# Gated feed-forward stages: the norm's per-token factor moved from the input to DVE's reading of PSUM

### Which function is being tuned?

```python
def rms_norm(t, g):
    tf = t.astype(jnp.float32)
    y = tf * lax.rsqrt(jnp.mean(tf * tf, axis=-1, keepdims=True) + NORM_EPS)
    return (y * g).astype(t.dtype)

def swiglu(h, w_in, w_out):
    gate, up = jnp.split(h @ w_in, 2, axis=-1)
    return (jax.nn.silu(gate) * up) @ w_out
...
        x = x + 0.5 * swiglu(rms_norm(x, ffn1_norm[l]), ffn1_w_in[l], ffn1_w_out[l]).astype(x.dtype)
```

### What does the change do?

TensorE now multiplies the weights with x times the norm's weights, split into hi and lo by ScalarE and DVE without the root. DVE computes the squares and adds the eight groups, and TensorE sums them with one product by ones, which stands behind the first pair of slabs. ScalarE makes the root after it has rounded the first two slabs and before it rounds the third. DVE multiplies gate and up by the per-token factor when it reads them from PSUM; silu then works in SBUF, and the product of both reads SBUF alone. In each slab TensorE starts when the hi part is there: the first 128 output features take all products with the hi part first and those with the lo part last. The 128 later ones follow in the same order. The matmuls that kept TensorE busy at the head are gone. In the first stage of a layer the norm's weights are loaded into a tile of their own, ahead of the slabs. Some semaphores that nothing waited for are dropped in other stages (cut at the end).

```diff
--- before.py
+++ after.py
@@ -368,6 +368,17 @@
         pe.wait_ge(self.lo_ready, i + 1)
         return self.hi[i % self.PLACES], self.lo[i % self.PLACES]
 
+    def next_rounded(self, pe):
+
+        i = self.K.eaten - self.n0
+        self.K.eaten += 1
+        pe.wait_ge(self.hi_ready, i + 1)
+        return self.view((self.hi[i % self.PLACES], self.lo[i % self.PLACES]))
+
+    def wait_rest(self, pe):
+
+        pe.wait_ge(self.lo_ready, self.K.eaten - self.n0)
+
     def next_view(self, pe, groups=KD, cols=HALF):
         return self.view(self.next_slab(pe), groups, cols)
 
@@ -401,6 +412,22 @@
         for k in range(kd):
             last = product3(pe, bank[:, i * cols:(i + 1) * cols], [p[:, k, tt * P:(tt + 1) * P] for p in act],
                             [p[:, k, 0:cols] for p in w], k == 0, k == kd - 1)
+    return last
+
+
+def feature_major_late(pe, split, bank, w, act, first=None):
+
+    for j in range(2):
+        out, col = bank[:, j * T:(j + 1) * T], slice(j * P, (j + 1) * P)
+        for k in range(KD):
+            if first is not None and j == 0:
+                first(k)
+            pe.matmul(out, w[0][:, k, col], act[0][:, k, :], start=(k == 0), stop=False)
+            pe.matmul(out, w[0][:, k, col], act[1][:, k, :], start=False, stop=False)
+        if j == 0:
+            split.wait_rest(pe)
+        for k in range(KD):
+            last = pe.matmul(out, w[1][:, k, col], act[0][:, k, :], start=False, stop=(k == KD - 1))
     return last
 
 
@@ -513,6 +540,55 @@
             K.slab_done(last)
 
 
+class LateNorm:
+
+
+
+
+
+    def __init__(self, K, ctx, tag, x, gain, parts, bank):
+        self.K, self.x, self.gain, self.parts, self.bank = K, x, gain, parts, bank
+        self.rstd = K.sb("rstd", [P, T], ctx=ctx)
+        self.squared, self.summed = K.sem(tag + "_squared"), K.sem(tag + "_summed")
+        self.rstd_ready = K.sem(tag + "_rstd_ready")
+
+    def act_parts(self, act):
+        for k in range(KD):
+            last = act.activation(self.parts.hi[:, k, :], self.x[:, k, :], ACT.Copy, scale=self.gain[:, k:k + 1])
+            if k % 2:
+                last.then_inc(self.parts.hi_ready, 1)
+
+    def act_root(self, act):
+        K = self.K
+        act.wait_ge(self.summed, 1)
+        K.act_own.after(act, act.activation(self.rstd[:, :], self.bank[:, 0:T], ACT.Ln, bias=K.c("eps"), scale=1.0 / D))
+        act.activation(self.rstd[:, :], self.rstd[:, :], ACT.Exp, scale=-0.5).then_inc(self.rstd_ready, 1)
+
+    def dve_parts(self, dve):
+        for k in range(KD):
+            if k % 2 == 0:
+                dve.wait_ge(self.parts.hi_ready, k // 2 + 1)
+            last = dve.scalar_tensor_tensor(self.parts.lo[:, k, :], self.x[:, k, :], self.gain[:, k:k + 1],
+                                            self.parts.hi[:, k, :].bitcast(F32), ALU.mult, ALU.subtract)
+            if k % 2:
+                last.then_inc(self.parts.lo_ready, 1)
+
+    def dve_squares(self, dve):
+
+        sq, own = self.K.h, self.K.dve_own
+        own.after(dve, dve.tensor_tensor(sq[:, :, :], self.x[:, :, :], self.x[:, :, :], ALU.mult))
+        for n in (4, 2):
+            own.after(dve, dve.tensor_tensor(sq[:, 0:n, :], sq[:, 0:n, :], sq[:, n:2 * n, :], ALU.add))
+        dve.tensor_tensor(sq[:, 0, :], sq[:, 0, :], sq[:, 1, :], ALU.add).then_inc(self.squared, 1)
+
+    def pe(self, pe):
+        pe.wait_ge(self.squared, 1)
+        pe.matmul(self.bank[:, 0:T], self.K.c("ones"), self.K.h[:, 0, :], start=True, stop=True).then_inc(self.summed, 1)
+
+    def all_tokens(self, n):
+        return self.rstd[:, :].unsqueeze(1).to_broadcast([P, n, T])
+
+
 def ffn_stage(K, tag, gain, l=None):
 
     nc = K.nc
@@ -520,18 +596,21 @@
     N = FK // 2
     with ExitStack() as ctx:
         hidden = Parts(K, ctx, tag + "_hidden", FK)
-        whole_hidden = K.sb("hidden", [P, 2, 2 * T], ctx=ctx)
-        gate = K.sb("gate", [P, 2, 2 * T], ctx=ctx)
+        whole_hidden = K.sb("hidden", [P, 2, 2, T], ctx=ctx)
+        gate = K.sb("gate", [P, 2, 2, T], ctx=ctx)
+        up = K.sb("up", [P, 2, T], ctx=ctx)
         parts = Parts(K, ctx, tag + "_h", KD)
-        norm = Norm(K, ctx, tag, K.x, K.h, gain, K.bank[4], parts=parts)
+        norm = LateNorm(K, ctx, tag, K.x, gain, parts, K.bank[5])
         split = Split(K, ctx, tag, n0, FK + 12)
         params = None if l is None else LayerParams(K, ctx, l)
-        silu_ready, product_ready = K.sem(tag + "_silu_ready"), K.sem(tag + "_product_ready")
-        x_updated = K.sem(tag + "_x_updated")
-        flat = lambda x: x.rearrange("p a t -> p (a t)")
+        gate_ready, silu_ready = K.sem(tag + "_gate_ready"), K.sem(tag + "_silu_ready")
+        product_ready, x_updated = K.sem(tag + "_product_ready"), K.sem(tag + "_x_updated")
+        pair = lambda b: K.bank[b][:, :].rearrange("p (a t) -> p a t", a=2)
         with nc.Block(no_gpsimd_drain=True) as block:
             @block.sync
             def _(sync):
+                if params is not None:
+                    params.sync_first(sync)
                 K.load_slabs(sync, n0 + RING)
                 if params is not None:
                     params.sync(sync)
@@ -543,34 +622,36 @@
 
             @block.scalar
             def _(act):
-                norm.act(act, between=lambda: split.act(act, 2))
+                if params is not None:
+                    act.wait_ge(params.first_ready, 1)
+                norm.act_parts(act)
+                split.act(act, 2)
+                norm.act_root(act)
                 for i in range(N):
                     split.act(act, 2 * i + 4)
-                    K.wait_slabs(act, n0 + 2 * i + 1)
-                    if i >= 2:
-                        act.wait_ge(product_ready, i - 1)
-                    act.activation(gate[:, i % 2, :], K.bank[2 * (i % 2)][:, :], ACT.Silu).then_inc(silu_ready, 1)
+                    act.wait_ge(gate_ready, i + 1)
+                    act.activation(gate[:, i % 2, :, :], gate[:, i % 2, :, :], ACT.Silu).then_inc(silu_ready, 1)
                     split.act(act, 2 * i + 5)
                     act.wait_ge(product_ready, i + 1)
-                    act.copy(flat(hidden.hi[:, pair_of(i), :]), whole_hidden[:, i % 2, :]).then_inc(hidden.hi_ready, 1)
+                    hidden.act(act, pair_of(i), whole_hidden[:, i % 2, :, :])
                 split.act(act, FK + 12)
 
             @block.tensor
             def _(pe):
-                norm.pe(pe)
                 if params is not None:
                     params.pe_first(pe)
-                keep_busy(K, pe, K.bank[5], 4)
                 for i in range(N):
                     if i == 2 and params is not None:
                         params.pe_rest(pe)
                     for part in range(2):
-                        w = split.next_view(pe)
+                        w = split.next_rounded(pe)
                         if i >= 2:
                             pe.wait_ge(product_ready, i - 1)
-                        K.slab_done(feature_major3(pe, K.bank[2 * (i % 2) + part], w, (parts.hi, parts.lo), KD, HALF,
-                                                   first=(lambda k: pe.wait_ge(parts.lo_ready, k // 2 + 1))
-                                                   if i == part == 0 else None))
+                        K.slab_done(feature_major_late(pe, split, K.bank[2 * (i % 2) + part], w, (parts.hi, parts.lo),
+                                                       first=(lambda k: pe.wait_ge(parts.lo_ready, k // 2 + 1))
+                                                       if i == part == 0 else None))
+                    if i == 0:
+                        norm.pe(pe)
                 pe.wait_ge(product_ready, N)
                 ffn_out_pe(K, pe, split, hidden, x_updated)
 
@@ -578,20 +659,31 @@
             def _(dve):
                 if params is not None:
                     params.dve_first(dve)
-                norm.dve(dve)
+                norm.dve_parts(dve)
+                norm.dve_squares(dve)
+                dve.wait_ge(norm.rstd_ready, 1)
                 for i in range(N + 1):
                     if i == 2 and params is not None:
                         params.dve_rest(dve)
                     if i < N:
+                        K.wait_slabs(dve, n0 + 2 * i + 1)
+                        if i >= 2:
+                            dve.wait_ge(product_ready, i - 1)
+                        dve.tensor_tensor(gate[:, i % 2, :, :], pair(2 * (i % 2)), norm.all_tokens(2), ALU.mult)\
+                            .then_inc(gate_ready, 1)
+                    if i >= 1:
+                        hidden.dve(dve, pair_of(i - 1), whole_hidden[:, (i - 1) % 2, :, :])
+                    if i < N:
+                        K.wait_slabs(dve, n0 + 2 * i + 2)
+                        if i >= 1:
+                            dve.wait_ge(product_ready, i)
+                        K.dve_own.after(dve, dve.tensor_tensor(up[:, :, :], pair(2 * (i % 2) + 1), norm.all_tokens(2),
```

(32 more changed lines are left out.)

### What did one profiled run look like?

How to read it: one execution, slowest core, us unless ns; L and a number is a source line. 1 busy time by engine, 2 the same in 40 slices (tenths; PEclk the granted TensorE clock), 3 DMA queues, 4 the chain that set the end, 5 groups by cost and what they waited for, 6 DMA issues and landing times. The chain is left out here.

```text
span 3004.1 us, 50742 instructions
## 1 busy us (share of the span) xinstructions
PE 2570.8 (86%) x22003; PEld 2235.9 (74%) x22003; DVE 1137.8 (38%) x2055; ACT 1144.7 (38%) x1567; POOL 1303.2 (43%) x452
## 2 busy tenths in 40 slices
PE   5998989776998998989786996989778878797888
PEld 4997775375997997865385996768567767696877
DVE  2113644423111113643423112377534544423991
ACT  4433421353433433421343433459522222533433
POOL 3774420152875874420151773423112211575655
PEclk8999979897998999988897998999979878898999
DMA  4553301431553554301431553321000000453442
GB/s 150 183 182 120 116 2 62 149 127 43 176 174 124 184 175 128 120 2 57 151 122 36 182 173 104 106 68 45 1 2 2 2 1 2 155 180 110 141 136 93
DMA packets 298723, 306.64 MB, mean 102 GB/s; under 512 B 7250, under 2 KB 294462, under 8 KB 298494
## 3 DMA queue, kind: packets, MB, share of 16 engines
q1 hardware_dynamic: 298493, 303.32, 30.8%
HBM read 302.25 MB, written 1.05 MB: 101 GB/s over the span
## 5 line engine op out<-in xcount | busy, mean ns | idle before, releaser
L360 POOL TENSOR_TENSOR slab_lo<-ring,slab_hi 128x2048 fp32r<-128x2048 f32 (+1 forms) x242 | 1096.3, 4539 | 1029.5 <-ACT slab_hi L351 1029.5
L351 ACT CAST slab_hi<-ring 128x2048 fp32r<-128x2048 f32 (+1 forms) x242 | 451.0, 1867 | 635.0 <-PE bank L383 576.5
L381 PE MATMUL bank<-ffn_h_hi,slab_hi 128*128 128x256 f32 x1408 | 401.5, 285 | 21.2 <-DVE ffn_h_lo L423 21.2
L382 PE MATMUL bank<-ffn_h_lo,slab_hi 128*128 128x256 f32 x1408 | 400.9, 285 | 0.0
L383 PE MATMUL bank<-ffn_h_hi,slab_lo 128*128 128x256 f32 x1408 | 400.9, 285 | 0.0
L381 PEld LDWEIGHTS bank<-ffn_h_hi,slab_hi 128*128 128x128 f32 x1408 | 273.0, 194 | 24.4 <-issue 24.4
L1227 POOL TENSOR_TENSOR inv_m<-inv_d,const 128x256 f32<-128x256 f32 x144 | 102.6, 727 | 410.0 <-ACT inv_d L1299 310.7
L382 PEld LDWEIGHTS bank<-ffn_h_lo,slab_hi 128*128 128x128 f32 x1408 | 272.9, 194 | 0.0
L383 PEld LDWEIGHTS bank<-ffn_h_hi,slab_lo 128*128 128x128 f32 x1408 | 272.9, 194 | 0.0
L381 PE MATMUL bank<-ffn_hidden_hi,slab_hi 128*128 128x256 f32 x704 | 199.6, 284 | 4.1 <-DVE hidden L590 4.1
L590 DVE TENSOR_TENSOR hidden<-gate,bank 128x512 f32<-128x512 f32 x44 | 30.2, 687 | 454.7 <-PE bank L383 454.7
(11 more groups left out here) (560 smaller groups left out, 6172.6 us busy)
## 6 DMA issues: line engine op xcount, KB each, us to landing
ring<-in_ffn_w_in SPq DMA_DIRECT2D x88, 1024.0 KB, 5.0
ring<-in_ffn_w_out SPq DMA_DIRECT2D x32, 1024.0 KB, 5.1
ring<-in_w_in SPq DMA_DIRECT2D x30, 1024.0 KB, 5.1
ring<-in_mix_w_in SPq DMA_DIRECT2D x24, 1024.0 KB, 5.2
ring<-in_w_mod SPq DMA_DIRECT2D x24, 1024.0 KB, 5.2
ring<-in_w_up SPq DMA_DIRECT2D x22, 1024.0 KB, 5.1
ring<-in_ffn_w_out SPq DMA_DIRECT2D x16, 768.0 KB, 4.5
ring<-in_mix_w_out SPq DMA_DIRECT2D x8, 1024.0 KB, 5.2
```

Of the source, the lines that this page charges most:

```text
L351: act.copy(self.hi[i % self.PLACES][:, 0:w], K.ring[n % RING][:, 0:w]).then_inc(self.hi_ready, 1)
L360: pool.tensor_tensor(self.lo[i % self.PLACES][:, 0:w], place[:, 0:w], self.hi[i % self.PLACES][:, 0:w].bitcast(F32), ALU.subtract).then_in ...
L381: pe.matmul(out, w[0], act[0], start=start, stop=False)
L382: pe.matmul(out, w[0], act[1], start=False, stop=False)
```

### How long did it take before?

| | before |
|---|---|
| median of 3 runs | 3012.17 us (3012.05 to 3018.46) |
| profiled execution | 3005.93 us, span 3004.1 us |
| TensorE busy | 2570.8 us (86%) |
| DVE busy | 1137.8 us (38%) |
| ScalarE busy | 1144.7 us (38%) |
| POOL busy | 1303.2 us (43%) |
| granted TensorE clock, mean of the span | 0.906 |

### What was predicted before the run?

TensorE was taken to set the pace, 5.77 us per slab, so only heads and tails could move the time: 2 x 4 + 2 x 0.5 - 4 x 0.75 = 6 us saved, less 2 us for clock, giving 3008 us, between 2997 and 3020.

### Faster or slower?

About level: a run takes 0.29% more time than it did.

The changed kernel took 3022.95 us (median of 6 runs, 3015.22 to 3024.13) where the kernel before took 3012.77 us beside it (6 runs, 3009.14 to 3018.46): a ratio of 1.0029, 95% interval 1.0015 to 1.0042. It is slower by about 0.3%; the forecast was 3008 us. The profiled execution took 3015.22 us, with a span of 3013.4 us and a mean granted clock of 0.899.

A forecast was written before the change was run, and what follows sets the result against it.

The forecast's parts named there:

- An earlier start of about 12 us: Stage heads: first product starts near 44 instead of 55.94 us (first stage), near 726.5 instead of 738.7 (second).
- A gap of about 5 us behind the first pair, and some 2.7 us more for POOL: Stage heads: TensorE stands about 5 us while the third slab awaits the root, then about 2.7 us for POOL's rest.
- Four microseconds kept in each second stage, half a microsecond in each first: Stage heads, counted to the fourth slab's end: 4 us kept in each second stage, 0.5 us in each first.
- Squares on DVE held by POOL, but hidden: Stage heads: POOL may hold DVE's squares as it did the first scaling (6.76 us for eight), mostly hidden behind the first pair.
- The tail, 0.75 us longer per stage: Stage tails: one more pass of 0.75 us between the last product and the output matmuls, in four stages.
- The added DVE passes fit into the loop: Inside the stages: two added DVE passes over PSUM per pair of slabs, about 0.69 us each, fit into two periods.
- Two microseconds in all for a slower clock, or, in the worst case, 3.8 us in each stage and a time of 3023 us: After the new gap: 2 us off for a slower clock; if it stays at half, about 3.8 us per stage, about 3023.
- the slower case: Clock at half for a slab's 32 later matmuls, 0.12 us longer each: about 3023 us; a slower result got 0.22.

### Why was the prediction wrong?

The main cause: TensorE now starts a stage about 12 us earlier, and all of it is given back within the first three slabs, some 3 us within the first pair of slabs and some 9 us behind it. Most of those 9 us are lost because ScalarE rounds the third slab only after the norm's root, and the root waits for a sum that TensorE computes behind the first pair. With the third slab rounded ahead of the root, and nothing else altered, the kernel took 2991.08 us instead of 3023 to 3024, and the ratio to the kernel before was 0.9903 (0.9873 to 0.9933). TensorE's gap of 4.8 us behind the first pair went, and 7 to 8 us came back in the head of each second stage; the four stages took 831 us in its trace instead of 856 to 860. Once the whole gain is given back, the longer tail of each stage is left, and the change loses.

Step by step:

- **An earlier start of about 12 us.** Right. The first product came 5.5 us after the start of a layer's second stage instead of 17.2, and 7.8 us after the start of the first layer's first stage instead of 20.1.
- **A gap of about 5 us behind the first pair, and some 2.7 us more for POOL.** Right in kind and nearly in size: 4.8 us from the start of the last product of the pair to that of the next, and then 1.3 to 2.2 us, start to start, between the third slab's first 16 products and the one that needs POOL's rest.
- **Four microseconds kept in each second stage, half a microsecond in each first.** This is the step that failed. Kept by the end of the fourth slab were between 0.1 and -1.7 us in the second stages, and -1.1 to 2.9 us in the first ones, by two traces of each kernel. Summed over the four heads, 176.7 and 180.6 us after stand against 177.5 and 178.4 us before: nothing kept, where 9 us were forecast, less 2 us for the clock. In a second stage the forecast set 12 us gained against 7.7 us lost behind the first pair, and so left 0.3 us for what the pair itself would lose. Measured are 11.7 us gained, 2.7 to 3.9 us lost within the pair, and 8.9 to 9.5 us behind it. Within the pair, TensorE was through with the first 16 products at about 731 us and then waited until 733.23 for POOL's rest of the first slab; POOL took 11.20 us for the two slabs' rests, with DVE's squares and additions beside it, instead of 8.98 in the kernel before, where the first rest was ready 8 us ahead of the first product:

```profile
726.05 8.98 POOL L360 TENSOR_TENSOR slab_lo<-ring,slab_hi 128x2048 fp32r<-128x2048 f32 x2 [56.89 <-ACT slab_hi L351]
```

  The granted clock was also 0.5 for the first 8.7 us of products, until 736.2 us, where it had been 0.5 for the first 5.5 us before. Behind the pair, the third slab's last product started 14.6 to 15.3 us after the pair's, which is 8.9 to 9.5 us more than its 5.76 us of work: the gap and the wait for POOL just named, and the clock, which was 0.5 again behind the gap, also for products that no longer had to wait.
- **Squares on DVE held by POOL, but hidden.** Right: they ended at 739.7 us and the first pair at 744.2, so the sum waited for TensorE. What was missed is the other direction, POOL held by them (the figures are in the last section).
- **The tail, 0.75 us longer per stage.** Right in kind, smaller in size: 1.1 or 1.5 us from the start of the last input product to that of the first output one became 1.8 us, 2.0 us over the four stages instead of 3. TensorE's waits for the last product of silu and up, in total over four stages, before and then after:

```profile
PE bank L381 <- DVE hidden L590: 4.1, 4, 1.2
```

```profile
PE bank L392 <- DVE hidden L685: 6.1, 4, 1.5
```

- **The added DVE passes fit into the loop.** Right: from the fourth slab on, both kernels take 103.7 to 103.8 us to the last input product. DVE's new groups, with busy time, mean ns, and idle time before:

```profile
L685 DVE TENSOR_TENSOR hidden<-up,gate 128x512 f32<-128x512 f32 x44 | 47.6, 1082 | 18.6 <-ACT gate L633 17.3
...
L672 DVE TENSOR_TENSOR gate<-bank,rstd 128x512 f32<-128x512 f32 x44 | 30.5, 692 | 188.5 <-PE bank L430 161.6 <-ACT rstd L565 26.8
```

- **Two microseconds in all for a slower clock, or, in the worst case, 3.8 us in each stage and a time of 3023 us.** The two microseconds were too few, and that the slower case named the time that came is luck: its sum was another. The third slab's 32 products behind the wait for POOL took 1.3 to 2.2 us longer than at a clock of 1.0, in every stage of the two traces, which is 6 and 7 us over the four. That is less than 3.8 us a stage, as the clock was back at 1.0 before the slab's end. This is part of the loss behind the pair that is counted above, not a term beside it. What would have been kept without it isn't shown: keeping TensorE busy in the gap moved the low clock to a later wait and left the time at 3023.11 us.

Two traces of either kernel put the stages at 0.4 to 5.2 us more than before, 2.8 us on the means. The medians differ by 10.2 us beside one set of runs and 6.4 us beside another, with intervals that begin at 3 to 5 us. So a few microseconds are not located. They are not seen in the parts that the change leaves alone: these took 2157.4 and 2156.4 us after, between the 2149.3 and 2163.3 us of two executions of the kernel before. But both traced executions of the changed kernel were quicker than its medians, at a mean clock of 0.899 and 0.897 where its other executions had 0.892 to 0.895. By these means (a clock of 0.894 over 3021 us, and the two traced ones over their spans) a typical execution spent, as an estimate, some 20 to 30 us more at a clock of 0.5 than the traced ones. Whether that lies in the stages or in the parts that the change leaves alone stays open. The change also drops the matmuls that kept TensorE busy ahead of the first product; no run puts them back, so what they would be worth with the early start isn't shown.

### What carries over to other kernels?

When a wait is taken away at the head of a stage, follow in the engines' program orders what was queued behind it: here an instruction that fed TensorE stood behind the one that now came later, and one slab's place in that order was worth 25 to 29 us in the traces and 32 us by the medians, six to eight times the 4 us of the forecast. Count a gain at the point where the pipeline is back in its steady period, not at the first instruction that starts earlier. And take the spread of one kernel's own executions first: with 15 us between two spans of the same kernel, a difference of 10 us is read stage by stage, on two traces of each.

### What did the runs show of the hardware?

POOL and DVE held each other up in both directions. In the head of the first layer's second stage DVE's squares of 128x2048 elements ended at 728.78 us, POOL's operation had begun at 727.53, and it and the next took 11.20 us together, where two took 8.98 us in the kernel before. DVE's two additions beside them took 5.45 us for 128x1024 elements and 4.98 us for 128x512, where the squares took 2.28 us for 128x2048. In the eight heads of the two traces of the changed kernel the squares overlapped POOL's first slab by 0.5 to 1.3 us, and that slab took 0.4 to 1.1 us more than its 4.5 us in the kernel before, in each head about 0.1 us less than the overlap. The Trainium skill says in "SBUF — State Buffer", section "SBUF: two separate sides", that DVE instructions with two SBUF inputs and GpSimd's share a pair of ports as an exclusive lock, which whoever starts first keeps for the whole instruction; the trace agrees, with 5.7 us for POOL's first slab instead of 4.5, and 1.25 us by which the squares overlapped it. DVE's product of two SBUF operands took 696 to 3258 ns, 727 ns in the median and 1082 ns on the mean, while the passes of the same size with one operand in PSUM took 691 and 692 ns on the mean.

The same kernel's spans were 3004.1 and 3019.0 us, with mixer and cross attention of the first layer at 473.3 us and a granted clock of 0.88 in one, and 482.1 us at 0.86 in the other; 292 of its 3108 matmuls started at a clock of 0.5 in the one and 374 in the other. The Trainium skill says in "TensorE: Matmul & The Clock Gate", section "Part 1: The HAM clock gate", that the number of slow matmuls changes from run to run of one kernel; the two traces agree.
